# The adaLN modulation as dot products on VectorE, a first norm worked off in shift/scale pairs, and gate weights loaded during the last projection chunk

### Which function is being tuned?

```python
def trunk_layer(x, cond, li, P, rope, ctx):
    mod = jax.nn.silu(cond) @ P['w_mod'][li] + P['b_mod'][li]
    sh1, sc1, g1, sh2, sc2, g2 = jnp.split(mod[:, None, :], 6, axis=-1)
    h = rms_norm(x, P['norm1'][li]) * (1 + sc1) + sh1
    if li % 2 == 0:
        mo, new_ctx = even_mixer(h, li, P, rope, ctx)
    else:
        mo, new_ctx = odd_mixer(h, li, P, rope, ctx)
    x = x + g1 * mo
    h = rms_norm(x, P['norm2'][li]) * (1 + sc2) + sh2
    x = x + g2 * swiglu(h, P['w_ffn_in'][li], P['w_ffn_out'][li])
    return x, new_ctx
```

### What was edited?

The weights of the modulation that the first norm needs are laid out one contiguous piece each, and its pieces come as pairs (shift block, scale block), so that four pairs of norm columns are worked off one after the other. The x tiles are loaded two to a piece, ahead of it. All other modulation weights are laid out transposed, 80 blocks of 128 output columns by 1,024 inputs; TensorE first spreads SiLU over all partitions in PSUM, and VectorE makes each block's two results by one full dot product each (scalar_tensor_tensor with accum_out). The partial sums, their stores, loads, picking matmuls and row copies are gone, and the modulation is finished at the end of the projection. The gate weights are loaded in the last chunk, into the projection's first weight buffer. `norm` becomes `first_norm`; its other uses had no caller.

```diff
+        ORDER = (0, 4, 1, 5, 2, 6, 3, 7)
...
+            w = self.program.t["w_mod"][self.ORDER[n]].rearrange("p (k n) -> p k n", k=KB)
+            sync.dma_start(self.raw[:, n % self.slots], w).then_inc(self.loaded[n % self.slots], 16)
...
+            self.per_chunk = self.total // (chunks - first_chunk)
+            self.raw = program.sb(stack, "mod_block", [P, self.SLOTS, D])
...
+        def make_rows(self, pe):
+            nc, silu = self.program.nc, self.program.silu_cond
+            for c in range(2):
+                for k in range(KB):
+                    mm = nc.tensor.transpose(self.rows[:, c, k * P:(k + 1) * P],
+                                             silu[:, c * KB + k:c * KB + k + 1].to_broadcast([P, P]), self.program.ident)
+            mm.then_inc(self.rows_made, 1)
+
+        def dot(self, dve, n):
+            nc = self.program.nc
+            if n == 0:
+                dve.wait_ge(self.rows_made, 1)
+            dve.wait_ge(self.loaded[n % self.SLOTS], 16 * (n // self.SLOTS + 1))
             for i in range(2):
...
+                if 2 * n + i >= 2:
+                    dve.wait_ge(self.dotted, 2 * n + i - 1)
+                nc.vector.scalar_tensor_tensor(out=self.products[:, i], in0=self.raw[:, n % self.SLOTS], scalar=1.0,
+                                               in1=self.rows[:, i], op0=ALU.mult, op1=ALU.mult,
+                                               accum_out=self.program.mod_dots[:, n, i:i + 1]).then_inc(self.dotted, 1)
...
+        items = [(t0, n, k) for pair in range(4) for t0, n in groups for k in (2 * pair, 2 * pair + 1)]
+        PER = 6
...
+                    def load_tile(t):
+                        sync.dma_start(x[:, t], self.t["x"][:, t]).then_inc(loaded[t], 16)
+
+                    for n in range(MOD_FIRST):
+                        for t in range(2 * n, min(2 * n + 2, NT)):
+                            load_tile(t)
+                        pieces.load(sync, n)
+                    ahead.start(sync)
...
+                    for n in range(5):
+                        for t in range(2 * n, min(2 * n + 2, NT)):
+                            squares(t)
+                        pieces.copy_row(act, n)
                     scale_and_shift(0)
-                    if not first:
-                        squares(groups[2])
+                    pieces.copy_row(act, 5)
                     scale_and_shift(1)
+                    pieces.copy_row(act, 6)
+                    pieces.copy_row(act, 7)
                     scale_and_shift(2)
+                    scale_and_shift(3)
...
+                    def modulation(pair):
+                        a, b = 2 * pair, 2 * pair + 2
+                        dve.wait_ge(pieces.turned, b)
+                        sums = pieces.pair_sums(pair)
+                        self.finish_modulation(0, a, b, sums[:, 0:2]).then_inc(pieces.taken, 1)
+                        self.finish_modulation(0, KB + a, KB + b, sums[:, 2:4]).then_inc(pieces.taken, 1)
+                        dve.wait_ge(pieces.taken, b)
+                        self.norm_scales(0, 0, a, b).then_inc(mod_own, 1)
+
...
+                    for i in range(3):
+                        normalise(i)
+                    for pair in range(4):
+                        modulation(pair)
+                        split_parts(pair)
...
+                    for n in range(MOD_FIRST):
+                        pieces.multiply(pe, n)
+                        if n > 0:
+                            pieces.turn(pe, n - 1)
+                        if n in (4, 5):
+                            turn_tokens(n - 4)
+                    turn_tokens(2)
+                    pieces.turn(pe, MOD_FIRST - 1)
+                    turn_tokens(3)
...
-                                if sums is not None and c >= len(normed):
-                                    parts = sums.UNITS * sums.PARTS
-                                    at = (c - len(normed)) * parts + parts * (t + 1) // NT
-                                    sums.load(sync, at + sums.SLOTS)
-                                    sums.store(sync, at // sums.PARTS)
-                            if sums is not None and c == len(normed) - 1:
-                                sums.load(sync, sums.SLOTS)
+                                if dots is not None and c >= len(normed):
+                                    at = (c - len(normed)) * dots.per_chunk + dots.per_chunk * (t + 1) // NT
+                                    dots.load(sync, at + dots.SLOTS)
+                                    if c == chunks - 1 and t == 0:
+                                        sync.wait_ge(lo_done, (chunks - 1) * 2)
+                                        sync.dma_start(gate_weights[0], self.t["w_gates"]).then_inc(gate_weights[1], 16)
+                            if dots is not None and c == len(normed) - 1:
+                                dots.load(sync, dots.SLOTS)
 
                     over_chunks(sync, body)
-                    if sums is not None:
-                        sums.wait_stored(sync)
+                    if gate_weights is not None:
+                        sync.wait_ge(gate_weights[1], 16)
...
+                    if dots is not None:
+                        dots.make_rows(pe)
...
-                            for u in range(sums.UNITS):
-                                sums.add(dve, (c - len(normed)) * sums.UNITS + u)
+                        if dots is not None:
+                            for u in range(dots.per_chunk):
+                                dots.dot(dve, (c - len(normed)) * dots.per_chunk + u)
...
+                        dve.wait_ge(dots.dotted, 2 * dots.total)
+                        split = 48 - 2 * MOD_FIRST
+                        self.finish_modulation(0, 2 * MOD_FIRST, 48, self.mod_dots[:, 0:split]).then_inc(mod_own, 1)
+                        self.finish_modulation(1, 0, 48, self.mod_dots[:, split:REST_BLOCKS]).then_inc(mod_own, 1)
+                        dve.wait_ge(mod_own, 2)
+                        for layer, which in ((0, 1), (1, 0), (1, 1)):
+                            self.norm_scales(layer, which).then_inc(mod_own, 1)
+                        dve.wait_ge(mod_own, 5)
...
-                    def take_rows(a, b):
-                        for n in range(a, b):
-                            act.wait_ge(acc_used, n + 1)
-                            if n >= 2:
-                                act.wait_ge(row_stored[n % 2], 16 * (n // 2))
-                            nc.scalar.activation(rows[:, n % 2], row_banks[0:2, n % 2], ACT.Copy).then_inc(row_read, 1)
-                            act.wait_ge(row_read, n + 1)
-                            at = MOD_FIRST * 256 + n * 512
-                            nc.scalar.dma_start(self.t["mod_rows"][:, at:at + 512], rows[:, n % 2]).then_inc(row_stored[n % 2], 16)
-
-                    act.wait_ge(loaded, 16)
-                    nc.scalar.activation(wg_hi[:], wg[:], ACT.Copy).then_inc(w_hi, 1)
+                    nc.scalar.activation(wg_hi[:], wg, ACT.Copy).then_inc(w_hi, 1)
 
                     act.wait_ge(own, self.n_abs)
                     nc.scalar.activation(ef[:], ef[:], ACT.Exp).then_inc(act_own, 1)
                     act.wait_ge(act_own, 1)
                     nc.scalar.activation(ef[:], ef[:], ACT.Ln, bias=1.0).then_inc(act_own, 1)
-                    take_rows(0, FIRST_ROWS)
                     act.wait_ge(own, self.n_rows)
                     nc.scalar.activation(row[:, 2:NQ], row[:, 2:NQ], ACT.Exp).then_inc(act_own, 1)
-                    take_rows(FIRST_ROWS, units)
-                    for i in range(2):
-                        act.wait_ge(row_stored[i], 16 * (units // 2))
...
-                    sync.dma_start(wg[:], self.t["w_gates"]).then_inc(loaded, 16)
-                    for n in range(units):
-                        if n >= SLOTS:
-                            sync.wait_ge(acc_used, n - SLOTS + 1)
-                        sync.dma_start(acc[:, n % SLOTS].rearrange("p c n -> p (c n)"), self.t["mod_acc"][n]).then_inc(acc_loaded[n % SLOTS], 16)
...
-                    for n in range(units):
-                        pe.wait_ge(acc_loaded[n % SLOTS], 16 * (n // SLOTS + 1))
-                        if n >= 2:
-                            pe.wait_ge(row_read, n - 1)
-                        for i in range(2):
-                            mm = nc.tensor.matmul(row_banks[0:2, n % 2], self.pick[:, i], acc[:, n % SLOTS, i], start=(i == 0), stop=(i == 1))
-                        mm.then_inc(acc_used, 1)
...
-                    dve.wait_ge(rest_turned, 1)
-                    split = 48 - 2 * MOD_FIRST
-                    sums = rest[:].rearrange("p c b -> p b c")
-                    self.finish_modulation(0, 2 * MOD_FIRST, 48, sums[:, 0:split]).then_inc(mod_own, 1)
-                    self.finish_modulation(1, 0, 48, sums[:, split:REST]).then_inc(mod_own, 1)
-                    dve.wait_ge(mod_own, 2)
```

(155 more changed lines are left out.)

66 lines of the change are left out of this document (22 added, 44 removed).

### Where does the old version spend its time?

One profiled execution on the slowest core, in us unless ns is written; L12 is line 12 of the kernel. 1 busy time (PEld: TensorE's weight loads), 2 busy tenths in 40 slices (PEclk: granted clock), 3 DMA queues, 4 the chain that ended last, 5 costly groups with the idle time before them and its releaser, 6 DMA issues. The chain is left out here.

```text
span 3736.8 us, 51549 instructions
## 1 busy us (share of the span) xinstructions
PE 3330.5 (89%) x17312; PEld 2891.4 (77%) x17312; DVE 2022.4 (54%) x3608; ACT 1156.3 (31%) x2671; POOL 1817.4 (49%) x1686
## 2 busy tenths in 40 slices
PE   6989877488798999999997868888889999999998
PEld 3777736367678999999986656777767899999998
DVE  3689846689752333333237758888864232333233
ACT  4111123467632011101103127888863111101110
POOL 0622116467502554455434538888850454465445
PEclk8999979599999999999998969999999999999999
DMA  5168841300112111101102120000020111101111
GB/s 196 57 229 285 286 159 44 99 21 17 35 67 68 35 49 47 39 34 51 45 12 98 63 83 21 17 17 14 12 96 9 60 51 45 39 34 51 44 39 51
DMA packets 141404, 254.04 MB, mean 68 GB/s; under 512 B 65785, under 2 KB 81433, under 8 KB 137665
## 3 DMA queue, kind: packets, MB, share of 16 engines
q1 hardware_dynamic: 141200, 252.39, 19.8%
q10 hardware_dynamic: 80, 0.08, 0.0%
HBM read 208.30 MB, written 44.91 MB: 68 GB/s over the span
## 5 line engine op out<-in xcount | busy, mean ns | idle before, releaser
L1031 POOL TENSOR_TENSOR x<-x,ff_gated 128x512 f32<-128x512 f32 x396 | 513.5, 1297 | 328.1 <-DVE ff_gated L1151 305.9
L1025 POOL TENSOR_TENSOR ff_lo<-ff_raw,ff_hi 128x1024 fp32r<-128x1024 f32 x132 | 328.9, 2500 | 521.0 <-ACT ff_hi L966 521.0
L1151 DVE TENSOR_TENSOR ff_gated<-ff_y_banks,gate_tokens 128x512 f32<-128x512 f32 x396 | 273.7, 691 | 408.0 <-PE ff_y_banks L1101 408.0
L966 ACT ACTIVATE ff_hi<-ff_raw 128x1024 fp32r<-128x1024 f32 x132 | 137.9, 1060 | 1116.5 <-PE ff_y_banks L1101 720.5
L1130 DVE TENSOR_TENSOR ff_silu<-ff_silu,ff_up_banks 128x384 f32<-128x384 f32 x132 | 72.6, 550 | 719.3 <-PE ff_up_banks L1070 719.3
L1066 PE MATMUL ff_gate_banks<-tokens_hi,ff_hi 128*128 128x384 f32 x1056 | 355.0, 336 | 15.0 <-POOL ff_lo L1025 15.0
L1067 PE MATMUL ff_gate_banks<-tokens_lo,ff_hi 128*128 128x384 f32 x1056 | 354.6, 336 | 0.0
L1067 PE MATMUL ff_up_banks<-tokens_lo,ff_hi 128*128 128x384 f32 x1056 | 353.2, 334 | 0.0
L1066 PE MATMUL ff_up_banks<-tokens_hi,ff_hi 128*128 128x384 f32 x1056 | 352.9, 334 | 0.0
L780 PE MATMUL tile_sum<-w_hi,tokens_hi 128*128 128x512 f32 x720 | 289.0, 401 | 49.6 <-DVE w_lo L811 19.3
L1099 PE MATMUL ff_y_banks<-ff_hi,ff_hidden_hi 128*128 128x512 f32 x792 | 311.3, 393 | 13.0 <-DVE ff_hidden_lo L1134 9.1
(11 more groups left out here) (289 smaller groups left out, 7651.7 us busy)
## 6 DMA issues: line engine op xcount, KB each, us to landing
ff_raw<-in_w_ffn SPq DMA_DIRECT2D x132, 512.0 KB, 3.2
mod_unit<-in_w_mod SPq DMA_DIRECT2D x80, 512.0 KB, 5.6
scratch_mixer_in<-tile_out SPq DMA_DIRECT2D x90, 256.0 KB, 2.6
w_raw<-in_w_in_even SPq DMA_DIRECT2D x14, 1024.0 KB, 9.1
scratch_mod_acc<-qk_work SPq DMA_DIRECT2D x20, 512.0 KB, 6.4
mod_acc_back<-scratch_mod_acc SPq DMA_DIRECT2D x20, 512.0 KB, 4.5
x<-in_x SPq DMA_DIRECT2D x18, 512.0 KB, 7.6
q_double<-scratch_mixer_in SPq DMA_DIRECT2D x72, 128.0 KB, 2.4
```

Source lines behind the costliest of these rows:

```text
L1025: pool.tensor_tensor(lo[:, u], raw[:, slot], hi[:, u].bitcast(F32), ALU.subtract).then_inc(lo_done, 1)
L1031: pool.tensor_tensor(self.x[:, t, cols], self.x[:, t, cols], y[:, m % YB], ALU.add).then_inc(added, 1)
```

### What were the times without the change?

| What | Value |
|---|---|
| time, median of 3 runs (lowest to highest) | 3740.11 us (3739.79 to 3741.31) |
| span of the profiled execution | 3736.8 us |
| busy over the span | PE 3330.5 us (89%), DVE 2022.4 (54%), POOL 1817.4 (49%), ACT 1156.3 (31%) |
| 240 to 280 us | PE busy 40.00 us with 175 matmuls, DVE 38.30, DMA share 0.90 |
| 480 to 520 us | PE busy 33.86 us, DVE 27.74, ACT 11.10, DMA share 0.48 |
| load of the gate weights | issued at 464.84 us |
| all DMA | 254.04 MB |

### What was predicted before the run?

The prediction took TensorE to pace the projection from chunk 2 on, VectorE the first norm's last part, with most gain in the gate stage; 2.5 + 8 + 1.5 + 1.6 + 5.5 + 1 - 1 = 19 us gave 3721 us, range 3711 to 3731.

### Faster or slower?

Change in run time: -0.94%.

The kernel after takes 3705.83 us (median of 4, 3704.94 to 3707.66) against 3739.95: 34.1 us less, ratio 0.9906, 95% interval 0.9892 to 0.992. It is faster, and by more than the forecast range allowed (3711 at its low end). The profiled executions span 3736.8 and 3704.8 us.

A forecast was written before the change was run, and what follows sets the result against it.

The forecast's parts named there:

- Dots as cheap as 1.3 us, hidden behind TensorE: Projection: a 1024-wide dot takes some 1.3 us; 32 a chunk make 42 us on VectorE, under TensorE's 50.
- The strongest counter-case, 2 us a dot: Projection: dots reading PSUM with a running sum cost 2 us, 160 take 320 against TensorE's 250; about 3790 us; slower 0.05.
- The gap from the projection to the gate matmuls, 8 us: Gate stage: without waits for the last accumulator's store and gate weights, TensorE's 14.6 us idle falls to some 6.5.
- The warmer clock in the gate matmuls: Gate stage: a warmer clock may give 1.5 us more.
- The rows around the last exponential, 1.6 + 5.5 - 1 = 6.1 us: Gate stage: row copies delay the exponential 1.6 us and TensorE's transposes 5.5; a colder clock there may take 1 back.
- The colder clock in the transposes: End of the gate stage: a colder clock in TensorE's transposes may take 1 us from the gain.
- Norm pairs, 2.5 us net: First norm: VectorE's splits start 6 us sooner, after x and five pieces, less about 1.2 us at each of three borders.
- The projection, no gain: Projection: TensorE sets the pace at about 50 us a chunk and its 12 us lost to tile_out stay; gain none.
- Modulation's finish out of the last mLSTM stage, 1 us: End of the mLSTM block: the finish of the modulation leaves it, for 1 us.

### Why was the prediction right on the side and too low in size?

The kernel became 34.1 us faster (3739.95 to 3705.83 us), not 19 as forecast, and lies below the low end of the range, 3711. The main cause is that the partial sums are gone, with their stores, reloads, picking matmuls and row copies. With the dot products and the new layout of the first weights alone, norm order and gate weights as before, the kernel took 3711.56 us beside 3740.27, 28.7 us less. In its trace the lead at the start of the mLSTM block is 24.4 of the final 32.7 us, and 3.0 of it come from the layout. The largest part is the end of the gate stage, 11.4 us. The steps that failed are the size of the term around the gate stage's last exponential (6.1 us forecast, 11.4 measured), the norm (2.5 and 7.9) and the projection (nothing and 3.7).

- **Dots as cheap as 1.3 us, hidden behind TensorE: right.** A dot took 1.22 us, and the next one started 1.14 us after it, so that VectorE was busy 36.6 us in a chunk of 49.9 us, not the 42 forecast. The strongest counter-case, 2 us a dot, did not come.
- **The gap from the projection to the gate matmuls, 8 us: right.** TensorE's wait fell from 14.6 to 5.5 us, and from the last to the first matmul 9.0 were gained. With the dots alone 5.6 came: the gate weights' load was issued 3.6 us after the last projection matmul instead of 7.9, as no accumulator had to be finished and stored, and it took 3.4 us instead of 4.7. The rest came by the early load of the gate weights, which put back cost 3.1. The warmer clock in the gate matmuls, 0.85 instead of 0.79 of full speed over their first 13 us, gave 0.7 us instead of 1.5.
- **The rows around the last exponential, 1.6 + 5.5 - 1 = 6.1 us: mechanism right, size wrong.** It was 11.4. Behind the exponential the term took six row copies of 1.3 us, two of them off the path. Two were off it indeed: the transposes started at 536.22 us, ahead of the last copy. But the other four rows were paced by TensorE's picking matmuls and not by ScalarE's copies. After one row copy (526.85 us) TensorE picked four rows from 527.57 to 536.29 us without a pause, 2.2 us each, and the transposes followed in its program. From the exponential's end to the transposes it was 9.3 us, not 5.5. Part of this was the clock, granted at 0.50 from 529 to 532 us, after TensorE had stood still for 3.8 us. Without the last six rows the stage's end came 9.3 us sooner. Ahead of the exponential it was 3.2 us, not 1.6, for behind the row copies stood ScalarE's table load of 1.3 us, which now runs at 474.81, 22 us ahead of need. The colder clock in the transposes cost the 1 us that was forecast (4.97 to 5.98 us). The Trainium skill, page "ScalarE: Activation LUTs", section "What ACT_TABLE_LOAD costs", gives about 1283 ns for such a load; the trace agrees with 1.28 us.
- **Norm pairs, 2.5 us net: wrong, 7.9.** The forecast was a start 6 us sooner less 3 x 1.2 us at the borders. The splits start 15.3 us sooner (56.73 to 41.45). The fifth piece's row is copied at 39.18 us, 10.2 us before the eighth's in the kernel before (49.37). The other 5.1 us were left out of the forecast, which took the splits to wait for the eight pieces only. In the kernel before, ScalarE's squares of the last two x tiles came behind the last piece, and the splits waited for them until 56 us. The borders cost more too, about 0.9, 5.1 and 0.9 us: at the middle one TensorE multiplies the last two pieces ahead of the tokens. The pairs were worth about 4.4 us and the early x tiles 1.3. The layout was worth about 2.2: with the old order but the new layout the first projection matmul came at 80.03 us instead of 82.19, and in a second such kernel at 79.24. The first piece was there 1.5 us sooner, and from 14 to 38 us the loads ran at 399 and 414 GB/s instead of 367. The Trainium skill, page "DMA: Bandwidth & Descriptors", section "Why small descriptors are slow (HBM only)", names a fixed overhead per packet; the trace is in line with it, with 1,805 packets for 9.94 MB instead of 6,528 for 8.81 MB.
- **The projection, no gain: wrong, 3.7 us.** The forecast assumed its waits would stay. From the first load of modulation weights beside it to the last projection matmul (chunks 2 to 6) it took 239.7 us instead of 242.2 (238.3 to 241.3 in the four other kernels with dots). Nearly all of this is TensorE's wait for tile_out: its three small waits, 1.6 us together, are gone in every kernel with dots, and the long one was 9.7 us instead of 10.4 (9.3 to 11.7 in the other four). That the stores and reloads of sums caused the small ones is likely and not shown. The first 283 recorded matmuls (chunk 0 and the start of chunk 1) took 65.4 us instead of 68.2. They had a granted clock of 2.4 GHz from the start, and in the kernel before, behind a gap of 10.4 us, the first 6 us of them ran at 1.2 GHz. In the kernel after the sixteen transposes that spread SiLU stand in that gap, and the clock rose during them. In a kernel that does the same up to there it rose only 5 us into the projection, and this stretch took 67.8 us. Between the two a longer wait for VectorE, 6.7 us instead of 5.1, took 1.5 back. Filling the gap with such transposes in the kernel before shortened the first stretch by 1 us of these 2.8, and no gain in the kernel's time was shown. So what the transposes do for the clock stays open.
- **Modulation's finish out of the last mLSTM stage, 1 us: right**, 1.3.

The sum of the terms fell short by 5.4 in the norm, 5.3 in the rows around the exponential and 3.7 in the projection, and the range of ten us either way did not hold their common direction.

### What carries over to other kernels?

Side work spread over an engine's idle time is charged where it is collected: the partial sums cost little while they were built, and 17 us where they were stored, reloaded, picked and copied while other engines waited (5.6 and 11.4). When side work stands in one engine's program ahead of a step that others wait for, find which engine sets its spacing, and count it at that spacing. Here it was TensorE's picking at 2.2 us a row and not the copy's 1.3. And look at the order of a program, not only at arrival of data: a tile that has landed is worth nothing while its first reader stands behind something else.

### What did the runs show of the hardware?

A scalar_tensor_tensor of 128x1024 with one operand in PSUM and a running sum took 1,218 ns, and its accumulator read 83 ns; in a row such dots started 1.14 us apart. Without a sum, 128x512 from SBUF took 736 ns. ScalarE's accumulator read took 185 ns. With rows of 8 KB instead of 1 KB in the modulation's pieces the loads of the first norm ran at 399 and 414 GB/s instead of 367. ScalarE's table load took 1.28 us, and the activations on both sides of it stood 1.32 us apart (472.31 to 473.63 us). Sixteen transposes ahead of the projection began at a granted clock of 1.2 GHz in six kernels. In two of them the projection's first matmuls still ran at 1.2 GHz, 0.63 us each, and in four at 2.4 GHz, 0.39 us; one of the two and one of the four do the same work up to there.
